# An 84-column projection with its weights as the stationary operand, turned back by TensorE

**Profiler page.** The page is one execution under the profiler, slowest core; times in us unless marked ns, Lnnn a source line. Parts: engine busy times, 40 slices in busy tenths (PEclk is TensorE's granted clock), DMA queues, the critical chain, the costliest instruction groups (busy, mean ns, idle before and its releaser), DMA issues.

```text
span 2936.5 us, 51721 instructions
## 1 busy us (share of the span) xinstructions
PE 2889.3 (98%) x19966; PEld 2576.4 (88%) x19966; DVE 1971.4 (67%) x3124; ACT 1314.7 (45%) x1965; POOL 0.2 (0%) x4
## 2 busy tenths in 40 slices
PE   9999999999999999999999999999999999999999
PEld 6888798888788887888888999999899999998999
DVE  5856763647747677464666667677776776787767
ACT  4432343423222342223345656555655555556555
POOL 0000000000000000000000000000000000000000
PEclk9999999999999999999999999999999999999999
DMA  8636542135545355452323665455446645554564
GB/s 249 201 103 183 180 148 81 36 101 173 157 140 175 115 158 161 125 158 86 115 87 105 193 180 166 138 162 173 144 148 196 184 138 154 163 165 143 159 197 145
DMA packets 610351, 439.50 MB, mean 150 GB/s; under 512 B 22172, under 2 KB 569848, under 8 KB 610040
## 3 DMA queue, kind: packets, MB, share of 16 engines
q1 hardware_dynamic: 609172, 436.70, 49.5%
q10 hardware_dynamic: 996, 0.23, 0.0%
HBM read 430.84 MB, written 1.05 MB: 147 GB/s over the span
## 4 chain that ended last, share of the span: by engine, by line
PE 90%; DVE 7%; ACT 1%; issue 1%; DMA 0%; SPq 0%; DVEq 0%; ACTq 0%
PE ps L489 28%; PE ps L491 27%; PE ps L490 27%; DVE wlo L438 2%; ACT whi L431 1%; PE ps L2041 1%; PE ps L2053 1%; PE ps L2021 1%; PE ps L1017 1%; PE ps L912 0%; PE ps L1499 0%; PE ps L1218 0%; PE ps L580 0%; DMA raw<-ffn_w_in 0%; PE ps L1952 0%
## 5 line engine op out<-in xcount | busy, mean ns | idle before, releaser
L489 PE MATMUL ps<-xh,whi 128*128 128x256 f32 (+1 forms) x3856 | 1226.1, 318 | 19.9 <-DVE xl L3133 4.2
L490 PE MATMUL ps<-xl,whi 128*128 128x256 f32 (+1 forms) x3856 | 1203.6, 312 | 0.0
L491 PE MATMUL ps<-xh,wlo 128*128 128x256 f32 (+1 forms) x3856 | 1203.6, 312 | 0.0
L438 DVE TENSOR_TENSOR wlo<-raw,whi 128x1024 fp32r<-128x1024 f32 x732 | 868.0, 1220 | 161.9 <-ACT whi L431 159.3
L431 ACT ACTIVATE whi<-raw 128x1024 fp32r<-128x1024 f32 x731 | 747.9, 1054 | 427.5 <-PE ps L491 372.7
L489 PEld LDWEIGHTS ps<-xh,whi 128*128 128x128 f32 x3856 | 727.3, 189 | 98.1 <-issue 40.3
L491 PEld LDWEIGHTS ps<-xh,wlo 128*128 128x128 f32 x3856 | 727.2, 189 | 46.4
L490 PEld LDWEIGHTS ps<-xl,whi 128*128 128x128 f32 x3856 | 728.4, 189 | 44.4
L489 PE MATMUL ps<-hid_h,whi 128*128 128x256 f32 (+1 forms) x1116 | 363.8, 326 | 0.2 <-DVE wlo L438 0.2
L491 PE MATMUL ps<-hid_h,wlo 128*128 128x256 f32 (+1 forms) x1116 | 361.7, 324 | 0.0
L490 PE MATMUL ps<-hid_l,whi 128*128 128x256 f32 (+1 forms) x1116 | 361.6, 324 | 0.0
(11 more groups left out here) (408 smaller groups left out, 2606.9 us busy)
## 6 DMA issues: line engine op xcount, KB each, us to landing
raw<-ffn_w_in SPq DMA_DIRECT2D x176, 512.0 KB, 5.9
mod_pair<-ada_w SPq DMA_DIRECT2D x56, 1024.0 KB, 5.1
raw<-w_in SPq DMA_DIRECT2D x96, 512.0 KB, 4.5
raw<-w_ffn_in SPq DMA_DIRECT2D x88, 512.0 KB, 4.8
raw<-w_gate SPq DMA_DIRECT2D x64, 512.0 KB, 3.8
raw<-ffn_w_out SPq DMA_DIRECT2D x64, 384.0 KB, 3.7
raw<-ffn_w_out SPq DMA_DIRECT2D x64, 320.0 KB, 3.6
mod_w<-ada_w SPq DMA_DIRECT2D x16, 1024.0 KB, 9.9
```

What stands on the lines that cost most here:

```text
L438: nc.vector.tensor_tensor(split_at(unit, wlo, s, h), raw[:, s, h, :], split_at(unit, whi, s, h).bitcast(F32), ALU.subtract).then_inc(S("lo ...
L489: nc.tensor.matmul(dst, w_h, x_h, start=start, stop=False)
L490: nc.tensor.matmul(dst, w_h, x_l, start=False, stop=False)
L491: return nc.tensor.matmul(dst, w_l, x_h, start=False, stop=stop)
```

**Old kernel.**

- time, median of 3 runs: 2939.81 us (2932.72 to 2941.73)
- span of the profiled execution: 2936.5 us
- TensorE matmul busy: 2889.3 us (98%)
- VectorE busy: 1971.4 us (67%)
- ScalarE busy: 1314.7 us (45%)
- share of the chain that ended last: TensorE 90%, VectorE 7%, ScalarE 1%
- granted TensorE clock, mean over the span: 0.995
- the 84-column matmuls: 96 records (of 3 lines x 32), 30.1 us of overlapping durations

**Task.**

```python
D_MODEL, SEQ, SSM_HEADS, FOX_HEADS, IDX_DIM, IDX_HEADS = 1024, 256, 8, 8, 64, 4

def hybrid_mixer(h, w_in, ...):
    u = h @ w_in
    (z, xs, bs, cs, dt_raw, fq, fk, fv, ff, mq, mk, mv, dq, dk, dv, iq, ik, iw) = split(u)
    y_ssm = mamba2_branch(z, xs, bs, cs, dt_raw, ...)
    y_fox = fox_branch(fq, fk, fv, ff, fox_fbias)
    y_moba = moba_branch(rope(mq), rope(mk), mv)
    y_dsa = dsa_branch(rope(dq), rope(dk), dv, rope(iq), rope(ik), iw)
    ys = jnp.stack([y_ssm, y_fox, y_moba, y_dsa], axis=2)
    proj = jnp.einsum('bsnc,ncd->bsnd', ys, w_branch)
    gates = jax.nn.sigmoid(h @ w_gate + b_gate).reshape(bsz, seq, 4, D_MODEL)
    return jnp.sum(gates * proj, axis=2) @ w_out

def mamba2_branch(z, xs, bs, cs, dt_raw, conv_w, conv_b, dt_bias, a_log, ...):
    xbc = silu(causal_dwconv(concat([xs, bs, cs]), conv_w, conv_b))
    dt = softplus(dt_raw + dt_bias)
    a = -exp(a_log)
    y = ssd_chunked(xh, dt, a, bh, ch) + ...       # cumulative sums of dt * a over the tokens

def fox_branch(q, k, v, f_logit, f_bias):
    cf = cumsum(log_sigmoid(f_logit + f_bias))
```

**Modification.** The weights (128 features x 84 columns) become the stationary operand and 256 tokens the moving one, so one layer has 24 matmuls of 256 columns in place of 48 of 84 columns. The result is 84 partitions x 256 tokens. VectorE copies it out of PSUM into `m_small`, ahead of conv(0). After the first block of the beside work TensorE transposes it back in two matmuls into bank 4, and VectorE copies that to `h_small` as before.

```diff
--- before.py
+++ after.py
@@ -297,6 +297,7 @@
         m_y = hm("m_y", [P, 4, T])
         a_ik2 = m_y[:, 3, :].rearrange("p (t n) -> p t n", n=P)
         m_d = hm("m_d", [P, 4])
+        m_small = m_y[0:84, 0, :]
 
         ha = Region(branch)
 
@@ -1904,14 +1905,19 @@
                          first=True)
                 norm_ready(1)(DC - 1)
                 pe.wait_ge(S("m_sw_lo"), layer + 1)
-                for t in range(NT):
-                    tt = slice(T + t * P, T + (t + 1) * P)
-                    for k in range(DC):
-                        m = three(ps[:, 5, t * 84:(t + 1) * 84], xh[:, k, tt], xl[:, k, tt],
-                                  m_sw_h[:, k, :], m_sw_l[:, k, :], k == 0, k == DC - 1)
+                for k in range(DC):
+                    m = three(ps[0:84, 5, 0:T], m_sw_h[:, k, :], m_sw_l[:, k, :],
+                              xh[:, k, T:2 * T], xl[:, k, T:2 * T], k == 0, k == DC - 1)
                 m.then_inc(S("m_small_mm"), 1)
                 pe.wait_ge(S("evac_done"), c.units + CREDIT)
-                beside_blocks(beside, 0)
+                for at, block_of in enumerate(beside.blocks[0]):
+                    beside_block(beside, *block_of)
+                    if at == 0:
+                        pe.wait_ge(S("m_small"), 2 * layer + 1)
+                        for t in range(NT):
+                            m = nc.tensor.transpose(ps[:, 4, t * 84:(t + 1) * 84], m_small[:, t * P:(t + 1) * P],
+                                                    ident[0:84, 0:84])
+                        m.then_inc(S("m_small_mm"), 1)
 
                 pe.wait_ge(S("m_dt"), 3 * layer + 3)
                 for t in range(NT):
@@ -1927,7 +1933,7 @@
                 beside_blocks(beside, 1)
 
                 pe.wait_ge(S("m_conv"), 2 * layer + 1)
-                pe.wait_ge(S("m_small"), layer + 1)
+                pe.wait_ge(S("m_small"), 2 * layer + 2)
                 for t in range(NT):
                     for k in range(4):
                         m = nc.tensor.transpose(ps[:, 4 + t, k * P:(k + 1) * P], m_cv[:, k, t * P:(t + 1) * P], ident)
@@ -3661,6 +3667,8 @@
                 dve.wait_ge(S("evac_done"), c.units + CREDIT)
                 early, late = beside.splits(0, 1), beside.splits(1, 2)
                 beside_dve(early)
+                dve.wait_ge(S("m_small_mm"), 2 * layer + 1)
+                nc.vector.tensor_copy(m_small, ps[0:84, 5, 0:T]).then_inc(S("m_small"), 1)
                 def conv(k):
 
                     w = lambda tap: V("conv_w_2", 32 * layer + 8 * tap + k)
@@ -3675,10 +3683,10 @@
                             link(ins)
 
                 conv(0)
-                dve.wait_ge(S("m_small_mm"), layer + 1)
-                nc.vector.tensor_copy(h_small[:, :, :].rearrange("p a b -> p (a b)"), ps[:, 5, 0:NT * 84])\
+                dve.wait_ge(S("m_small_mm"), 2 * layer + 2)
+                nc.vector.tensor_copy(h_small[:, :, :].rearrange("p a b -> p (a b)"), ps[:, 4, 0:NT * 84])\
                     .then_inc(S("m_small"), 1)
-                dve.wait_ge(S("m_small"), layer + 1)
+                dve.wait_ge(S("m_small"), 2 * layer + 2)
                 per_tile = lambda a: a.unsqueeze(1).to_broadcast([P, NT, 8])
                 of_dt = lambda j: m_dt[:, j, :].rearrange("p (t n) -> p t n", n=16)[:, :, 0:8]
                 of_ff = lambda j: m_dt[:, j, :].rearrange("p (t n) -> p t n", n=16)[:, :, 8:16]
```

**After the run.** The edit hardly moved the run time (+0.19%).

| | before | after |
|---|---|---|
| median of 13 runs each | 2939.0 us (2932.72 to 2942.88) | 2945.93 us (2938.9 to 2954.22) |
| ratio to before, 95% interval | | 1.0019 (1.001 to 1.0028) |
| the profiled execution: time, span | (span 2936.5 us) | 2943.44 us, span 2941.7 us |
| granted clock, mean over the span | 0.995 | 0.995 |

By the bound of 0.3% that is no change, but it is clear of the noise and it is on the slower side: 0.19% of 2940 us are 5.6 us, with 2.9 to 8.2 us as the interval. The two medians lie 6.9 us apart, which is within that interval.

The account below looks back on a forecast made before the run. The prediction took VectorE's dt chain as the bound: TensorE would reach the sums about 5.3 us earlier per layer, gain 1.7 and wait 3.6. Two layers give 3.5 us, so 2939.8 becomes 2936.3 us, range 2929 to 2944.

Parts of the forecast that it names:

- The projection gets cheaper: Small projection in the last two layers: 24 matmuls of 256 columns take about 2.8 us instead of 6.0.
- Turning the result back costs about 0.4 us: Between the two blocks behind the small projection: turning the result back costs TensorE about 0.4 us.
- VectorE's chain doesn't move and TensorE waits 3.6 us for it: At the dt sums: last dt operation stays at 1827.03 us; of about 5.3 us, TensorE turns 3.6 into waiting.
- The 1.7 us that are left per layer last to the end: Behind the dt sums: convolutions keep enough room, so 1.7 us per layer lasts; two layers give 3.5 us.
- the strongest way to a slower kernel: New 3.6 us wait lowers the clock some 7 us, costing 3.4 us per layer; about 2943 us; slower overall 0.10.
- The fall of the clock in the 84-column stretch belongs to the kernel before and is given back: Behind the small projection: 84-column matmuls cause clock 0.50 from 1820.9 to 1826.1 us; at full clock, following blocks take 2.8 us.
- the change stays within 0.3%: Whole kernel: 2936.3 us against 2939.8 is no change by the 0.3% bound; chance 0.77.

**Why the prediction was right and wrong.**

The main cause of the measured outcome is the clock behind a new wait. With the new projection TensorE reaches the cumulative sums of dt early and stands still for 3.54 us, and in all four layer passes that were profiled (two executions, two layers each) its clock fell to half speed during the wait or within 1.5 us behind it, and stayed there for 6.8 or 10.2 us. The region from the first matmul of the projection to the products of the convolution's result `m_cv` then took 26.9 to 28.1 us, and the work between the two layers' regions took the same 552 us as before. With that wait filled by 30 further matmuls whose result nobody reads, the clock stayed at 1.00, that region took 23.8 us in each layer, and the kernel went from 1.0019 to 0.9997 of the time of the kernel before.

- **The projection gets cheaper: right.** The prediction took 24 matmuls of 256 columns for about 2.8 us against 6.0 us for 48 of 84 columns. In the trace they run from 1816.51 to 1819.32 us, 2.8 us. But 1.5 of the 6.0 us had passed at half clock already: the clock fell at 1819.3 us, within the 84-column matmuls, where the prediction had it full until their end. At full clock the 48 take 5.3 us, so at equal clock the saving is 2.5 us.
- **Turning the result back costs about 0.4 us: right as a bound.** The two transposes lengthen TensorE's stream by about 0.2 us, and the copy of 84 x 256 takes 0.41 us on VectorE. Added alone to the kernel before they gave 0.9998 of its time (0.9988 to 1.0007).
- **VectorE's chain doesn't move and TensorE waits 3.6 us for it: right for the layer it was read from.** There the last dt operation starts 12.13 us after the first small matmul (12.21 before). In the other layer it was at 12.87 us before, because VectorE had to wait for the slow projection, and is at 12.13 now. The wait is 3.54 us in both layers.
- **The 1.7 us that are left per layer last to the end, so the time is 2936.3 us: wrong.** This is the step that failed. It took the clock for full behind the wait, and gave no reason for it. With a full clock the arithmetic holds: with the wait filled by 30 matmuls the region takes 23.8 us, 1.8 less than the 25.6 us that the profiled execution of the kernel before shows. But the clock doesn't stay full: the regions of the kernel after take 26.9, 26.9, 28.1 and 28.0 us, which is 1.3 to 2.5 us more than those 25.6 and not 1.7 less. The prediction named just this as the strongest way to a slower kernel and put it at 2943 us, but its sum left it out and no chance stood beside it. The measured ratio of 1.0019 puts the kernel 5.6 us above the one before, where that way had 3.4. In the profiles it was the rule and not the exception: four passes of four.
- **The fall of the clock in the 84-column stretch belongs to the kernel before and is given back: wrong as a sure gain.** It was read from one execution and taken as a fixed cost. It is a matter of the execution: with the old projection the region took 25.6, 25.6, 25.6 and 24.2 us in four passes with a fall, and 23.8 and 23.6 us in two passes without one (these two with the added copy and transposes, which cost nothing measurable). At full clock TensorE is ready for the sums 1.09 us ahead of the VectorE chain with the old projection too, so both projections give the same region of 23.6 to 23.8 us. What could be saved was not 3.5 us but what the falls cost on average. They take about 2.8 us of clock time by the estimate of the next point, and a fall that takes 3.4 us of clock time makes the region only 1.8 us longer (25.6 against 23.8), as the rest would have gone into that wait. So some 1.5 us, also an estimate, were there to be saved in the two layers together, and the kernel with the filled wait gained 0.9 us (interval: 4.1 us gained to 2.4 us lost). Of 29 runs of the kernel before 14 had a mean clock of 0.998 or 0.999; of 13 runs of the kernel after one had 0.998 and none more.
- **The size of the loss.** The mean clock tells it a second way. The clock time lost to the lower level, one less the mean clock times the span, was 13.1 us on average over the 13 runs of the kernel after, 7.9 us over 29 runs of the kernel before and 5.1 us over 11 runs with the wait filled. Taking the last as the loss outside the region, the falls in it take 2.8 us before (7.9 less 5.1) and 8.0 us after (13.1 less 5.1). The kernel after loses 5.2 us more than the one before, and it is 5.6 us slower. This is an estimate, and that it fits so closely is partly luck. The clocks are rounded to 0.001, 2.9 us of span; by the spread of the runs each of the three averages is uncertain by 0.6 to 1.1 us; outside the region the eight profiled executions lost anything from about 2 to about 11 us; and the runs were made on different occasions. Another 17 runs of the kernel before, beside later kernels, lost 11.4 us on average, nearly as much as the kernel after: how often its clock falls differs between occasions, and why is open.
- **The range and the chances.** The forecast of 3.5 us gained came out as 5.6 us lost. The time of 2945.93 us lies 1.9 us above the upper end of the range, 2944. That the change stays within 0.3% was given 0.77 and came true, with the sign the wrong way.

What stays open is how much of the fall is the wait's own and how much that of the sixteen narrow matmuls behind it. With waits of 0.72 and 1.09 us ahead of the same sums the clock never fell behind them (four passes), with 1.78 us it fell in one of two, with 3.54 us in four of four; in two of these, both of one execution, it fell before the sums had begun. A wait of 2.14 us in another place, ahead of the products of `m_cv`, was followed by a fall as well, and one of 2.24 us there was not. So the length of the wait decides, at least for the most part. No run left the wait and took the narrow matmuls away.

**What to carry to other kernels.**

Matmuls saved ahead of a wait for another engine are not saved time; they lengthen the wait, and a wait of a few us can cost more at half clock than the matmuls did (here 3.1 to 4.3 us in each layer, against 2.5 us of matmuls). Before making TensorE faster in a place, look at which engine's chain ends the next wait there and shorten that chain (not tried here), or bring other needed work in front of the wait and check that no later wait opens, as it did here. A stretch at the lower clock that one profile shows is a cost with a chance, not a fixed one: compare the mean clocks of many runs before counting it as a gain.

**What the runs showed of the hardware.**

- TensorE's clock fell to 0.50 in the kernel before with no idle time in the records at all: the 48 matmuls with 84 moving columns start 0.11 us apart, as far apart as matmuls with 256 columns, and 4.5 us into them the clock fell from 2.4 to 1.2 GHz for 6.8 us. In three further passes it fell 3.8, 3.2 and 5.6 us after their start, for 6.8, 6.8 and 3.4 us. In two passes of the same 48 matmuls in the kernel with the added copy and transposes, which run only 8.1 us after their start, it didn't fall, so it is a matter of the execution there. No fall came during the new projection, with 256 moving columns (ten passes in five executions).
- Falls came at other times in equal executions, also relative to the work: during the wait in both layers of one, 0.4 and 1.5 us into the sums in the two layers of another. The Trainium skill, "TensorE: Matmul & The Clock Gate", section "What's actually happening", says that the chip judges the activity in a window that runs freely and does not start with the kernel, so that the place of a change varies from run to run. The traces agree: behind the same wait of 3.54 us the clock fell at these different places, and the region took 26.9 us in one execution and 28.1 us in the other.
- Once down, the clock came back only some time into a dense stream: in the kernel after the wait ended at 1828.86 us, the clock was at 0.50 from 1829.3 us to 1836.1 us, and TensorE was busy all that time, from 1832.03 us on with matmuls of 256 columns.
